# Out-projection and expert stage merged into one block, with the first token tile ahead

**Profiler page.** One profiled execution on the slowest core, in us unless ns is written; L12 is line 12 of the kernel. 1 busy time (PEld: TensorE's weight loads), 2 busy tenths in 40 slices (PEclk: granted clock), 3 DMA queues, 4 the chain that ended last, 5 costly groups with the idle time before them and its releaser, 6 DMA issues. The chain is left out here.

```text
span 1381.4 us, 19910 instructions
## 1 busy us (share of the span) xinstructions
PE 1196.5 (87%) x7708; PEld 820.7 (59%) x7708; DVE 960.7 (70%) x2109; ACT 430.8 (31%) x907; POOL 276.2 (20%) x264
## 2 busy tenths in 40 slices
PE   5887998888888888878888777788999979999998
PEld 2787866654333433334343222237999869999998
DVE  0695236599786878879686876576868878566552
ACT  2651225321111111101111010117576474544431
POOL 0000000044444444444434343420000000000000
PEclk9899999989999999999999999999999999999999
DMA  9356059799999999999999999976556704466553
GB/s 394 158 220 204 13 221 427 299 393 422 421 421 422 421 421 421 413 422 412 421 416 408 422 408 413 420 319 284 208 228 244 289 17 175 192 244 243 184 198 138
DMA packets 50765, 428.17 MB, mean 310 GB/s; under 512 B 5744, under 2 KB 7920, under 8 KB 8304
## 3 DMA queue, kind: packets, MB, share of 16 engines
q0 software_dynamic: 36864, 268.45, 47.0%
q1 hardware_dynamic: 13808, 158.46, 29.8%
HBM read 423.51 MB, written 1.05 MB: 307 GB/s over the span
## 5 line engine op out<-in xcount | busy, mean ns | idle before, releaser
L1469 PE MATMUL bank<-arena 128*128 128x512 f32 x1024 | 497.5, 615 | 112.3 <-DVE arena L1640 112.0
L1469 PEld LDWEIGHTS bank<-arena 128*128 128x128 f32 x1024 | 177.2, 190 | 417.2 <-DVE arena L1640 276.5
L1704 DVE CUSTOM_DVE_ANT_0 arena<-arena 128x1024 f32<-128x1024 f32 x256 | 313.4, 1225 | 135.1 <-DMA arena<-experts_in,arena 133.9
L1374 POOL DMA_INDIRECT arena<-experts_in,arena x256 | 275.6, 1077 | 605.7 <-PE bank L1469 352.6
L556 PE MATMUL bank<-rounded,rounded 128*128 128x256 f32 x1264 | 370.7, 293 | 27.9 <-DVE rounded L513 13.5
L557 PE MATMUL bank<-rounded,rounded 128*128 128x256 f32 x1264 | 361.5, 286 | 0.0
L558 PE MATMUL bank<-rounded,ring_r 128*128 128x256 f32 x1264 | 361.1, 286 | 0.0
L556 PEld LDWEIGHTS bank<-rounded,rounded 128*128 128x128 f32 x1264 | 245.8, 194 | 36.2 <-issue 25.8
L531 DVE TENSOR_TENSOR ring_r<-ring,rounded 128x1024 fp32r<-128x1024 f32 (+2 forms) x155 | 194.4, 1263 | 104.6 <-ACT rounded L526 103.7
L557 PEld LDWEIGHTS bank<-rounded,rounded 128*128 128x128 f32 x1264 | 245.6, 194 | 3.6 <-issue 3.3
L558 PEld LDWEIGHTS bank<-rounded,ring_r 128*128 128x128 f32 x1264 | 245.7, 194 | 0.0
(11 more groups left out here) (281 smaller groups left out, 991.5 us busy)
## 6 DMA issues: line engine op xcount, KB each, us to landing
ring<-slots_in SPq DMA_DIRECT2D x68, 2048.0 KB, 8.8
arena<-slots_in SPq DMA_DIRECT2D x4, 2048.0 KB, 23.5
arena<-experts_in,arena POOLq DMA_INDIRECT x256, 13.6
xT<-xT_in SPq DMA_DIRECT2D x1, 1024.0 KB, 10.8
mixT<-slots_in SPq DMA_DIRECT2D x1, 1024.0 KB, 29.2
out_dram<-xT SPq DMA_DIRECT2D x1, 1024.0 KB, 3.9
arena<-slots_in SPq DMA_DIRECT2D x1, 768.0 KB, 12.1
uT<-arena SPq DMA_DIRECT2D x4, 142.0 KB, 9.7
```

Source lines behind the costliest of these rows:

```text
L1374: pool.indirect_dma_start(rows[:, r % GRING, :], None, experts_in, bass.IndirectOffsetOnAxis(ap=expert[:, tt, at:at + 1], axis=0)).then_in ...
L1469: ins = pe.matmul(psum[2 * tt + half][:, :], diag[:, r % DIAGS, :], rows[:, r % GRING, D + 512 * half:D + 512 * half + 512], start=(h == 0 ...
L1704: dve.tensor_tensor_reduce(rows[:, r % GRING, 0:D], rows[:, r % GRING, 0:D], utok[:, tt, :], 1.0, 0.0, ALU.mult, ALU.add, hdot[:, r:r + 1] ...
```

**Timings so far.**

| | us |
|---|---|
| median of 3 runs (1382.36 to 1386.22) | 1383.0 |
| the profiled execution, its own time | 1383.49 |
| span of the profiled execution | 1381.4 |
| PE busy | 1196.5 (87%) |
| DVE busy | 960.7 (70%) |
| ACT busy | 430.8 (31%) |
| DMA gathers (L1374) issued, first and last | 275.3 and 914.4 |
| dot product of one row (L1704, DVE), mean | 1.225 |
| high part of a piece (L526, ACT) and low part (L531, DVE), means | 1.080, 1.263 |

**Reference program.**

```python
mix = jnp.concatenate([y_conv, y_rwkv], axis=-1) @ w_out[l]
x = x + gt_mix[:, None, :] * mix
u = modulate(rmsnorm(x, norm_ffn_g[l]), sh_ffn, sc_ffn)
x = x + gt_ffn[:, None, :] * peer_ffn(u, peer_w_q[l], peer_sub_keys[l], peer_u[l], peer_v[l])

def chunk(xc):                      # peer_ffn, 128 tokens at a time
    q = (xc @ w_q).reshape(tc, PEER_HEADS, 2, PEER_DQ // 2)
    s = jnp.einsum('thpd,hpkd->thpk', q, sub_keys).astype(F32)
    s_top, i_top = lax.top_k(s, PEER_TOPK)
    cand = s_top[:, :, 0, :, None] + s_top[:, :, 1, None, :]
    cand_idx = i_top[:, :, 0, :, None] * PEER_NKEYS + i_top[:, :, 1, None, :]
    best, pos = lax.top_k(cand.reshape(tc, PEER_HEADS, PEER_TOPK * PEER_TOPK), PEER_TOPK)
    expert = jnp.take_along_axis(cand_idx.reshape(...), pos, axis=-1)
    gate = jax.nn.softmax(best, axis=-1)
    ue = jnp.take(expert_u, expert, axis=0)
    ve = jnp.take(expert_v, expert, axis=0)
    h = jax.nn.gelu(jnp.einsum('thkd,td->thk', ue, xc).astype(F32), approximate=False)
    return jnp.einsum('thk,thkd->td', (gate * h).astype(xc.dtype), ve)
```

**Modification.** The out-projection leaves its own block and is done inside the expert block. Piece 0 is still made for all 256 tokens; pieces 1 to 7 are made for tile 0 first, with two matmuls a k-tile (the moving operand holds the high and the low part of the 128 tokens side by side), and their squares are summed at once. Norm, shift, the first two query pieces, scores and top-k follow for tile 0 alone, with tile 1's pieces 7 and 6 ahead of the query pieces on TensorE and the other five behind the scores. Tile 1's residual adds stand behind tile 0's top-k on VectorE, its norm and query pieces behind that, and its top-k is spread over the first six rows of head 0; head 1's top-k takes two steps a row from row 10 on. Query pieces 2 to 5 are spread over the rows of head 0. The DMA queue loads the keys first and then the modulation weights, behind the split of the activations, and GpSimd waits for the part of that area that a row needs, not for all of it. Some PSUM banks and small buffers change places.

```diff
-        residual_block("o1", "w_out", eight, mixT, mod1[:, 16:24], (after("ada_b"), after("w_out")), 0, early_rows=True)
+        OWN = (4, 0, 1, 2, 3, 6, 5, 4)
+        T1_ORDER = (7, 6, 1, 2, 3, 4, 5)
...
             def _(sp):
-                load_slots(sp, after("w_out"), SLOTS["w_in2"][0])
+                sp.wait_ge(split_xlo, O1_XBASE + KT // 2)
+                sp.dma_start(mixT[:, :, :].rearrange("p a t -> p (a t)"), slots_in[KEYS_AT][:, 0:2 * HEADS * NKEYS]
+                             ).then_inc(keys_loaded, 16)
+                for j in range(4):
+                    sp.dma_start(early[:, j, :], slots_in[EARLY_ROWS + j]).then_inc(early_loaded[j], 16)
+                load_slots(sp, after("ada_b"), SLOTS["w_in2"][0])
...
             def _(pool):
-                pool.wait_ge(early_used, 4)
...
+                            else:
+                                pool.wait_ge(early_used, r // 2 + 1)
+                                if r == GRING - 1:
+                                    pool.wait_ge(gv_col, 4)
...
+                def o1_tile(tt, i):
+                    pe.wait_ge(split_lo, O1_BASE + i + 1)
+                    if tt and i == 7:
+                        pe.wait_ge(o1_ev, 8)
+                    hi, lo = o1_part[:, OWN[i]], o1_weights(i, True)
+                    at = 2 * P * tt
+                    for k in range(KT):
+                        pe.matmul(psum[i][:, at:at + 2 * P], hi[:, k, :], xp[:, k, tt].rearrange("p h c -> p (h c)"),
+                                  start=(k == 0), stop=False, skip_group_check=True)
+                        ins = pe.matmul(psum[i][:, at:at + P], lo[:, k, :], xp[:, k, tt, 0, :], start=False,
+                                        stop=(k == KT - 1), skip_group_check=True)
+                    ins.then_inc(o1_mm, 1)
...
-                pe_mod(pe, 3, 0, 2)
-                wait_slot(pe, SLOTS["w_q"][0])
-                for k in range(KT):
-                    pe.wait_ge(nm_shift, shifted[0] + k + 1)
-                    for i in range(PLAIN):
-                        ins = pe.matmul(psum[4 + i][:, 0:T], slot(SLOTS["w_q"][0])[:, k, i * P:(i + 1) * P], uT[:, k, :],
...
-                scores(0)
-                pe_mod(pe, 3, 2, KT)
...
-                piece(2)
-                piece(3)
-                pe_mod_cols(pe, 3)
+                o1_first()
+                for i in range(1, KT):
+                    o1_tile(0, i)
+                    o1_sum(0, i - 1, i - 1)
+                o1_sum(0, KT - 1, KT - 1)
+                o1_tile(1, 7)
+                o1_tile(1, 6)
+                first_pieces(0)
+                first_scores(0)
+                input_flips(0)
+                o1_tile(1, 1)
+                pe_mod(pe, 3, 0, KT)
+                pe.wait_ge(ut_ev, 4)
+                o1_tile(1, 2)
+                pe_mod_cols(pe, 3)
+                for i in (3, 4, 5):
+                    o1_tile(1, i)
+                for j, i in enumerate((T1_ORDER[0], 0) + T1_ORDER[1:]):
+                    o1_sum(1, j, i)
+                first_pieces(1)
+                first_scores(1)
+                pe.wait_ge(mod2_read, 1)
+                input_flips(1)
...
+                o1_hi_part(0)
...
+                for i in range(1, 5):
+                    o1_hi_part(i)
+                for i in range(KT):
+                    o1_square(0, i)
+                    if i + 5 < KT:
+                        o1_hi_part(i + 5)
+                first_root(0)
+                first_shift(0)
...
+                for i in range(1, 4):
+                    o1_lo_part(i)
+                for i in range(KT):
+                    if i + 4 < KT:
+                        o1_lo_part(i + 4)
+                    o1_add(0, i)
+                normalized(0)
+                dve.wait_ge(fq_mm, 2)
+                dve.tensor_copy(first_q[:, 1, :], psum[5][:, 0:P]).then_inc(wq_ev1, 1)
+                dve.wait_ge(o1_mm, o1_place(1, 6) + 1)
+                for step in range(17):
+                    first_top(step, slice(0, 1))
+                dve.wait_ge(ut_ev, 4)
+                for i in T1_ORDER:
+                    o1_add(1, i)
+                    if i == 4:
+                        dve.sem_inc(slot_used[W1 % RING], 1)
+                dve.sem_inc(slot_used[(W1 + 1) % RING], 1)
+                dve_mod(dve, 3).then_inc(mod2_read, 1)
+                gates(0, slice(0, 1))
+                wq.dve_lo(dve, 0)
+                wq.dve_lo(dve, 1)
+                normalized(1)
                 wq.dve_x(dve)
...
+                            if h == 0 and n < 6:
+                                for step in range(3 * n, min(3 * n + 3, 17)):
+                                    first_top(step, slice(1, TT))
...
-                            m = n if h else n - LATER
+                            for m in ((n,) if h else (2 * n - 19, 2 * n - 18)):
...
```

More of the change, by code:

```diff
@@ L264, in act_mod @@
                 act.wait_ge(gv_col, g)
[L265 removed]
+            act.copy(mrow, psum[MOD_BANK[g]][:, :]).then_inc(gv_out, 1)
         def pe_mod_cols(pe, g):
             pe.wait_ge(gv_out, g + 1)
[L269 removed]
             for m in range(4):
                 ins = pe.matmul(psum[MOD_BANK[g]][:, 0:16].rearrange("p (j m) -> p m j", m=4)[:, m, :],
[L272 removed]
+                                mrow[:, m * P:(m + 1) * P], ident[:, 0:P:32], start=True, stop=True)
             ins.then_inc(gv_col, 1)
@@ L1331, in build @@
                    buffers=2, x_at=6144)
-        NORMED = norms[0] - 1
+        fx_ms, fx_rstd, fx_n, fx_shift = (sem("fx_" + x) for x in ("ms", "rstd", "n", "shift"))
+        fq_mm = sem("fq_mm")
+        FX_BANK = (psum[0][:, 256:384], psum[7][:, 0:P])
+        UT_BANK = ((1, 2, 3, 7), (0, 1))
+        VALUE_BANK = (2, 0)
         def q_tile(i):
@@ new lines, in o1_sum, with first_pieces @@
+                def o1_sum(tt, j, i):
+                    if tt == 0 and i == 0:
+                        pe.wait_ge(o1_ev, 1)
+                    pe.wait_ge(o1_sq, o1_place(tt, i) + 1 if i else 1)
+                    ins = pe.matmul(FX_BANK[tt], ones, uT[:, i, half_tile(tt)], start=(j == 0), stop=(j == KT - 1))
+                    if j == KT - 1:
+                        ins.then_inc(fx_ms, 1)
+                def first_pieces(tt):
+                    if tt == 0:
+                        wait_slot(pe, SLOTS["w_q"][0])
+                    else:
+                        pe.wait_ge(wq_ev, 1)
+                        pe.wait_ge(wq_ev1, 1)
+                        pe.wait_ge(o1_ev, T1_DONE)
+                    for k in range(KT):
+                        pe.wait_ge(fx_shift, KT * tt + k + 1)
+                        for i in range(PLAIN):
+                            ins = pe.matmul(psum[4 + i][:, 0:P], slot(SLOTS["w_q"][0])[:, k, i * P:(i + 1) * P],
+                                            uT[:, k, half_tile(tt)], start=(k == 0), stop=(k == KT - 1))
+                            if k == KT - 1:
+                                ins.then_inc(wq_mm if tt else fq_mm, 1)
@@ new lines, in first_scores @@
+                def first_scores(tt):
+                    if tt == 0:
+                        pe.wait_ge(wq_ev, 1)
+                        pe.wait_ge(wq_ev1, 1)
+                        pe.wait_ge(keys_loaded, 16)
+                    else:
+                        pe.wait_ge(wq_ev, 2)
+                        pe.wait_ge(wq_ev1, 2)
+                    for p in range(2):
+                        ins = pe.matmul(psum[6][:, (2 * tt + p) * NKEYS:(2 * tt + p + 1) * NKEYS],
+                                        q_tile(p)[:, 1, :] if tt else first_q[:, p, :], keys[:, p, :],
+                                        start=True, stop=True)
+                    ins.then_inc(sc_mm if tt else fq_mm, 1)
@@ L1392, in scores, with input_flips @@
+                def input_flips(tt):
+                    each = KT // len(UT_BANK[tt])
+                    for k in range(KT):
+                        b, j = UT_BANK[tt][k // each], k % each
+                        ins = pe.transpose(psum[b][:, j * P:(j + 1) * P], uT[:, k, half_tile(tt)], ident)
+                        if j == each - 1:
+                            ins.then_inc(ut_mm, 1)
+                def scores(h):
+                    pe.wait_ge(wq_ev, 2 * h + 2)
                     if h >= 2:
@@ L1454, in _ @@
                             r, n = row_of(h, tt, k), tt * TOPK + k
-                            if h < HEADS - 2:
+                            if h == 0:
+                                if n in (2, 5, 10, 14):
+                                    piece((2, 5, 10, 14).index(n) + 2)
+                                if n == 8:
+                                    scores(1)
+                                if n == 22:
+                                    scores(2)
+                            elif h < HEADS - 2:
                                 if n == 4:
@@ L1536, in _ @@
                                 for half in range(2):
```

(51 more changed lines are left out.)

224 lines of the change are left out of this document (118 added, 106 removed).

**Predicted.** The prediction took the DMA engines to bound the kernel from 275.3 us on: eight microseconds won by an earlier first gather, ten moved in by weight slots, about 2 us lost, giving 1385 us, range 1377 to 1393.

**Outcome.** The edit cost 1.5% of the run time.

The changed kernel takes 1403.7 us (1402.7 to 1406.7, 4 runs) against 1382.7 us before: a ratio of 1.0153, 95% interval 1.0135 to 1.0171, some 21 us slower. The forecast was 1385 us with a range of 1377 to 1393 us. The profiled execution's span is 1400.9 us, 19.5 us above that of before. In the trace of the changed kernel the out-projection starts at 221.97 us (first split copy of ScalarE), before at 224.00 us. That copy is called the start of the stage; times within the stage are compared from there where two or three microseconds matter.

The account below looks back on a forecast made before the run.

Parts of the forecast that it names:

- From 275.3 us on the kernel is bound by the DMA engines: Gather stage: 256 gathers of 1 MB run at 405 to 415 GB/s, some 2.5 us each, so only DMA idle time counts.
- 8 us sooner: Start of the gathers: the shortened chain ahead lets the first gather start near 267 us, eight microseconds won.
- Tile 0's last residual add: Out-projection: this add was to come near 247 us, where the last residual add before stood at 251.7 us.
- the 3.3 of the forecast: Out-projection's last pieces: paced by copy, subtract, add and square in turn, about 3.3 us a piece.
- The way from the add to the top-k: Ahead of the gathers: norm and half-width pieces behind two of tile 1's pieces take about 9 us.
- Ten moved in: Gather stage: two 2 MB query-weight slots, formerly loaded in the gap, run among the gathers and add 10 us.
- may starve the gathers a little more: First rows of head 0: VectorE's added top-k work may starve the gathers a little; no separate size in the sum.
- the worst case: Head 0: VectorE falls over eight rows behind, gathers idle 6 to 8 us, 1392 us; slower by over 0.3% had chance 0.37.

Follow-up runs that it names:

- the seven other kernels of the table: Further edits of the changed kernel, to slot loads, tile 1's top-k, query pieces, early rows or head 1's top-k steps; ratios to before from 1.0108 to 1.0196.

**Why the prediction was wrong.**

The main cause first. From the start of the out-projection to about the 26th row of the gather stage the changed kernel is not paced by its DMA engines, but by a chain of VectorE, ScalarE and TensorE that hand work to each other, each in the order in which the kernel lists its instructions. The change, which splits the out-projection into two halves of 128 tokens (tile 0 first, tile 1 behind it) and moves work of tile 1 among the rows, makes that chain 23.8 us longer: VectorE works 6.4 us more (105.9 against 99.5 us) and waits 16.3 us more (37.1 against 20.8 us), and none of these waits is for a gather. The eight row buffers stay full meanwhile, the DMA engines move 328 GB/s in place of 421 from 300 to 380 us (17.7 us lost), and the kernel ends 21 us later. That the first gather starts sooner is worth nothing: with the gathers held back by 9.1 us the kernel took the same time (ratio to before 1.0158, without the hold 1.0153).

That the split block ahead of the rows costs this, and not only the crowded rows, is shown by a run in which tile 1's top-k and two of the query pieces among the rows were put back ahead of the first row. It still took 1.0134 times the time of before. There the part from the first split copy of the out-projection to the first row's dot product, where the two halves' adds, norms and products stand, took 83.2 us against 63.0, and the 25 rows behind it 61.7 us against 58.8. The smaller changes of that part, the order of its loads and its PSUM banks, were not taken back one by one.

- "From 275.3 us on the kernel is bound by the DMA engines", said of the gather stage: this is the step that failed, and the rest of the sum hung on it. The transfers did run at 405 to 415 GB/s before, but VectorE was busy 55.4 of the 58.8 us from the first dot product to the 26th: the DMA engines were only just kept fed. A stage in which two limits nearly touch was read as having one.
- The first gather "8 us sooner": mis-sized, 4.1 us from the first split copy. Tile 0's last residual add came 27.4 us after that copy, where the adds for all 256 tokens had taken 27.7 us; it had been forecast 4 to 5 us sooner. Three of the low parts of the weights wait in turn on ScalarE's copy of the high part, which stands behind a square, which stands behind a residual add, some 3.2 us a piece, near the 3.3 of the forecast; but the last pieces came 2.07 us apart on TensorE, each one for half the tokens with its sum of squares, not half of the 2.88 us that a whole piece took before. The way from the add to the top-k, forecast at 9 us, took 9.7, and the top-k 10.0 where 10.6 were forecast.
- "Ten moved in", the 10 us of DMA time for two 2 MB weight slots: they cost nothing that shows. With these slots loaded twice the kernel took the same time (1.0156), and the DMA engines were busy where they had been idle. The slots' bytes did move among the gathers, but no gather stood in line behind them: the ninth waited 22.08 us for a buffer to be let go.
- VectorE "may starve the gathers a little more", at the worst by 6 to 8 us and 1392 us: the right kind of loss, which the sum put at nothing and the worst case at less than half of what it was. It measured 17.7 us, and not from VectorE's work alone. With tile 1's top-k left out the kernel was 6 us faster, and VectorE's 8.9 us of spared work turned into 8.2 us of waits, mostly for gelus (15.1 us in place of 8.0) that stand behind ScalarE's copies of the query pieces, which wait for TensorE. These waits were not in the forecast at all.

Two other orders were tried and did not shorten the chain. Four rows handled ahead of tile 1's norm and pieces let the first buffers go about 13 us sooner and gave 1.0196, so the late first release is not the cause. The top-k of the second head at one step a row, in place of two, gave 1.0190, with 9.8 us more of VectorE's waits; what the crowded rows cost is not shown by it. The Trainium skill, on the page Perfetto Trace Analysis, section Optimization Strategy, says that a repeated gap on the engine that should be saturated can mean too few buffers. Here the gap on the DMA engines does stand at full buffers, but letting four of them go sooner moved the gap and did not close it; no run had more than eight buffers.

What stays open is how the 16.3 us of waits divide among the handoffs. The gelu waits (7.5 us more), the waits for high parts of weights (6.5 us more), the 5.7 us at tile 1's residual adds and the wait for tile 0's query piece (2.8 us more) are read from the trace, and some waits of before are gone. When the top-k was left out, when query pieces stood ahead, and when the stall at the adds was gone, other waits mostly took the place of what was saved. Two were taken away together once (top-k left out and two query pieces ahead: 1.0117), and that kernel still lost 16 us.

**What to carry to other kernels.**

A stage whose DMA share is 1.00 may have little to spare on the engines that empty its buffers, as here, where VectorE was busy 55.4 of 58.8 us; ask how busy the busiest of them is from the first buffer used to the one where it has caught up, and whether a wait on the transfer ends its gaps. Where those engines set the pace, starting the transfers sooner bought only as many transfers as there were buffers, eight here. And splitting a block to let one half go first had its price in three places: narrower operations, a second copy of each handoff, and work that used to run under a wait and then stood in program order behind or among the work it was to free.

**What the runs showed of the hardware.**

A piece with half the tokens is not half the time on TensorE: a pair of matmuls of 256 and 128 columns took 0.23 us a k-tile where three of 256 columns had taken 0.36 us, so with eight k-tiles the two halves of a piece took 3.7 us (two times 1.84) and the whole one 2.88 us.

When the gathers started while VectorE was in tile 1's residual adds, VectorE stood for 4.93 us on products that TensorE had done 4 us earlier, with the releaser named remote:

```profile
273.86 0.35 DVE L1829 SCALAR_TENSOR_TENSOR xT<-bank,mod,xT 128x128 f32<-128x128 f32 x1
279.15 0.35 DVE L1828 SCALAR_TENSOR_TENSOR xT<-bank,mod,xT 128x128 f32<-128x128 f32 x1 [4.93 <-remote]
```

The same stall, 4.91 to 4.95 us, stands in the seven other kernels of the table whose gathers start there, and with the gathers held until behind these adds it was absent. So it goes with the gathers' start; how the one causes the other is not shown.

The exponential between two gelus took two table loads of 1.28 us each on ScalarE. The Trainium skill's page ScalarE activation tables: per-element evaluation and per-set limits, section What a function is on this engine, has functions of different sets 1283 ns apart; the trace agrees.
